# A matrix-vector product on DVE or on TensorE, and the order of the first loads, in a decoder block with a product-key expert layer

**Trace summary.** One profiled execution on the slowest core, in us unless ns is written; L12 is line 12 of the kernel. 1 busy time (PEld: TensorE's weight loads), 2 busy tenths in 40 slices (PEclk: granted clock), 3 DMA queues, 4 the chain that ended last, 5 costly groups with the idle time before them and its releaser, 6 DMA issues.

```text
span 1829.3 us, 28046 instructions
## 1 busy us (share of the span) xinstructions
PE 1493.4 (82%) x8406; PEld 1019.4 (56%) x8406; DVE 1314.5 (72%) x2818; ACT 667.9 (37%) x1721; POOL 638.1 (35%) x553
## 2 busy tenths in 40 slices
PE   6898877678983598988888888897988888889884
PEld 6567444556873465555555555555655555555552
DVE  1123332576887778988888898898888987877876
ACT  0112222222118945455444544545444544011011
POOL 0000000000002034554555546455464454655562
PEclk9997889798995699999999999998999999999998
DMA  8832002111442258988989889898898988999995
GB/s 304 336 107 72 1 12 92 58 57 60 138 146 97 92 211 301 388 318 333 357 306 367 330 300 380 301 377 318 298 390 311 360 342 292 411 358 362 410 365 226
DMA packets 131990, 470.28 MB, mean 257 GB/s; under 512 B 14545, under 2 KB 16337, under 8 KB 131793
## 3 DMA queue, kind: packets, MB, share of 16 engines
q0 software_dynamic: 73728, 268.47, 38.5%
q1 hardware_dynamic: 57184, 197.27, 29.2%
q10 hardware_dynamic: 1008, 3.67, 0.5%
HBM read 465.16 MB, written 4.19 MB: 257 GB/s over the span
## 4 chain that ended last, share of the span: by engine, by line
DVE 36%; PE 20%; issue 14%; DMA 14%; DVEq 8%; ACT 4%; POOL 3%; SPq 1%; ACTq 0%; POOLq 0%
DVE x_sb L1222 10%; DMA work<-in_down,staged 8%; DVE work L1209 7%; PE mm L1339 6%; DVE W L1189 5%; PE mm L1357 4%; DVEq L1188 4%; PE mm L1397 4%; PE mm L1444 4%; DMA work<-in_up,staged 3%; ACT W L754 2%; DVE W L1184 2%; DMA wring<-in_w_ada 1%; POOL work L570 1%; DMA x_sb<-in_x 1%
## 5 line engine op out<-in xcount | busy, mean ns | idle before, releaser
L1493 PE MATMUL mm<-h2T,wring 128*128 128x256 f32 x2048 | 465.4, 381 | 13.0 <-ACT work L773 13.0
L1493 PEld LDWEIGHTS mm<-h2T,wring 128*128 128x128 f32 x2048 | 390.1, 191 | 122.3 <-issue 74.7
L570 POOL DMA_INDIRECT work<-in_down,staged x256 | 300.5, 1174 | 239.4 <-DVE work L1209 159.2
L570 POOL DMA_INDIRECT work<-in_up,staged x256 | 302.0, 1180 | 218.6 <-DVE x_sb L1222 152.0
L754 ACT ACTIVATE W<-iota,W 128x128 bf16<-128x128 f32 x928 | 284.0, 387 | 256.9 <-DVE W L1183 256.8
L1222 DVE SCALAR_TENSOR_TENSOR x_sb<-work,x_sb 128x1024 f32<-128x1024 f32 x256 | 328.8, 1284 | 33.3 <-DMA work<-in_up,staged 7.6
L1209 DVE CUSTOM_DVE_ANT_0 work<-work,x_sb 128x1024 bf16<-128x1024 f32 x256 | 302.6, 1222 | 67.4 <-DMA work<-in_down,staged 66.1
L1485 PE MATMUL tr<-W 128*128 128x32 bf16 x3072 | 98.7, 179 | 148.4 <-ACT W L758 140.6
L1485 PEld LDWEIGHTS tr<-W 128*128 128x128 bf16 x3072 | 90.4, 98 | 178.4 <-ACT W L758 162.7
L1504 PE MATMUL sc<-wring,work 128*128 128x512 f32 x256 | 147.6, 706 | 26.4 <-DVE work L1228 25.5
L1504 PE MATMUL sc<-h2T,work 128*128 128x512 f32 x256 | 130.0, 632 | 26.7 <-DVE work L1228 26.6
(11 more groups left out here) (211 smaller groups left out, 1688.1 us busy)
## 6 DMA issues: line engine op xcount, KB each, us to landing
wring<-in_down_tiles SPq DMA_DIRECT2D x128, 512.0 KB, 8.5
wring<-in_up SPq DMA_DIRECT2D x64, 512.0 KB, 6.8
h2T<-in_up SPq DMA_DIRECT2D x64, 512.0 KB, 4.9
wring<-in_w_ada SPq DMA_DIRECT2D x48, 512.0 KB, 4.5
wring<-in_w_query SPq DMA_DIRECT2D x32, 512.0 KB, 3.3
W<-in_w_in SPq DMA_DIRECT2D x3, 2048.0 KB, 17.7
W<-in_w_out SPq DMA_DIRECT2D x1, 4096.0 KB, 12.7
work<-in_down,staged POOLq DMA_INDIRECT x256, 8.9
```

What stands on the lines that cost most here:

```text
L570: nc.gpsimd.indirect_dma_start(ring[:, r % RING], None, table, bass.IndirectOffsetOnAxis(ap=staged[:, side, r:r + 1], axis=0),).then_inc(a ...
L1493: last = T.matmul(mm[:, bank, 0:DT], tile_down[slot][:, k], h2T[:, 0, k], start=(k == 0), stop=(k == KD - 1))
```

**Starting point.**

| | before |
|---|---|
| median of 3 runs | 1831.22 us (1829.61 to 1832.15) |
| span of the profiled execution | 1829.3 us |
| PE busy | 1493.4 us, 82% |
| DVE busy | 1314.5 us, 72% |
| ACT busy | 667.9 us, 37% |
| POOL busy | 638.1 us, 35% |
| DMA, mean over the span | 257 GB/s |

**Task.**

```python
c_act = silu(c)                                  # c: [1, 1024]
mod = c_act @ w_ada + b_ada                      # [1, 6*1024]
sh1, sc1, gt1, sh2, sc2, gt2 = split(mod, 6)
h = rms_norm(x, g_pre_mix) * (1 + sc1) + sh1     # x: [512, 1024]
y = hybrid_mixer(h, w_in, ..., w_out)            # attention and spatial gating, then @ w_out
x = x + gt1 * rms_norm(y, g_post_mix)
h = rms_norm(x, g_pre_ffn) * (1 + sc2) + sh2
y = peer_ffn(h, w_query, sub_keys, expert_down, expert_up)
x = x + gt2 * rms_norm(y, g_post_ffn)
```

**Patch.** w_ada is laid out with one output element in each partition (1,024 inputs along it). c is loaded as a row repeated over all partitions, and each chunk is one multiply-and-accumulate instruction of DVE that leaves 128 elements of the modulation as a column. The two row vectors are made from their columns by a diagonal matrix and one matmul with ones for each half. x is loaded whole ahead of w_in, w_out behind all chunks of w_ada, and three stages stand elsewhere in the list.

```diff
 # steps()
         if s == 0:
-            out.append(("ADA_ROW", GT1))
+            out += [("ADA_COL", GT1), ("ADA_ROW", GT1), ("ADA_COL", SH2)]
         if s == 1:
-            out += [("ADA_COL", SH2), ("ADA_COL", SC2)]
+            out += [("ADA_COL", SC2), ("ADA_COL", GT2)]
...
 # SyncE
-            sp.dma_start(col[:], cols).then_inc(consts_in, 16)
-            sp.dma_start(x_sb[:, 0], x[0:P, :]).then_inc(x_in, 16)
+            sp.dma_start(c_full, c_row.partition_broadcast(P)).then_inc(first_in, 16)
+            sp.dma_start(col[:], cols).then_inc(first_in, 16)
+            sp.dma_start(x_sb[:, 0], x[0:P, :]).then_inc(x_in[0], 16)
+            for n in range(2 * KD):
+                chunk(n, w_ada[n])
             sp.dma_start(ident[:], ident_in).then_inc(consts_in, 16)
+            for b in range(1, NB):
+                sp.dma_start(x_sb[:, b], x[b * P:(b + 1) * P, :]).then_inc(x_in[b], 16)
...
-            sp.dma_start(yn, rows[D:2 * D].partition_broadcast(P)).then_inc(consts_in, 16)
-            for n in range(2 * KD):
-                chunk(n, w_ada[n])
             for c, (first, n) in enumerate(PROJ):
                 sp.dma_start(win_sb[:, :, first:first + n],
...
-            sp.wait_ge(x_in, 16)
-            for b in range(1, NB):
-                sp.dma_start(x_sb[:, b], x[b * P:(b + 1) * P, :]).then_inc(x_in, 16)
-                sp.wait_ge(x_in, 16 * (b + 1))
+            sp.dma_start(wsT, w_s).then_inc(consts_late, 16)
+            for n in range(2 * KD, 6 * KD):
+                chunk(n, w_ada[ada_order[n // KD] * KD + n % KD])
             sp.dma_start(wout_sb, w_out.rearrange("(k p) n -> p k n", p=P)).then_inc(wout_in, 16)
-            for n in range(2 * KD, 5 * KD):
-                chunk(n, w_ada[n])
...
-            for n in range(KD):
-                chunk(5 * KD + 2 * HP + n, w_ada[GT2 * KD + n])
...
 # ScalarE
-            act.wait_ge(consts_in, 16 * N_CONSTS)
-            nc.scalar.activation(c_act[:], col[:, COL_C:COL_C + KD], ACT.Silu).then_inc(c_ready, 1)
+            act.wait_ge(first_in, 32)
+            nc.scalar.activation(c_full, c_full, ACT.Silu).then_inc(c_ready, 1)
...
 # VectorE, ada_col
-                for half in range(2):
-                    bank, turn = MM["ada", v, half]
-                    dve.wait_ge(mm_full[bank], turn + 1)
-                    link(V.tensor_tensor(square, mm[:, bank, :].rearrange("p (m n) -> p m n", m=4),
-                                         ident[:].unsqueeze(1).broadcast_to([P, 4, P]), ALU.mult))
-                    dve.sem_inc(mm_free[bank], 1)
-                    link(V.tensor_reduce(m[:, half * 4:(half + 1) * 4], square, AX_X, ALU.add))
+                for k in range(KD):
+                    n = ada_chunks[0]
+                    ada_chunks[0] += 1
+                    w = wring[:, n % WRING].rearrange("p k n -> p (k n)")
+                    dve.wait_ge(chunk_in[n % WRING], 16 * (n // WRING + 1))
+                    V.tensor_tensor_reduce(out=w, in0=w, in1=c_full, scale=1.0, scalar=0.0, op0=ALU.mult,
+                                           op1=ALU.add, accum_out=m[:, k:k + 1]).then_inc(chunk_used, 1)
+                dve.wait_ge(chunk_used, ada_chunks[0])
...
 # VectorE, ada_row
-                    link(V.tensor_tensor(gain[:, cols_], mm[:, bank, :], gain[:, cols_], ALU.add))
+                    V.tensor_tensor(square.rearrange("p (m n) -> p m n", m=4),
+                                    mod[:, v * KD + 4 * half:v * KD + 4 * half + 4].unsqueeze(2)
+                                    .broadcast_to([P, 4, P]),
+                                    ident[:].unsqueeze(1).broadcast_to([P, 4, P]), ALU.mult).then_inc(diag_ready, 1)
+                    dve.wait_ge(mm_full[bank], turn + 1)
+                    link(V.tensor_tensor(gain[:, cols_], mm[:, bank, :], gain[:, cols_], ALU.mult))
...
 # TensorE
-            def modulation(v, m, left):
-                bank, turn = MM["ada", v, m // 4]
-                if m % 4 == 0:
-                    fill(MM, mm_free, ("ada", v, m // 4))
-                w = chunk()
-                for k in range(KD):
-                    last = T.matmul(mm[:, bank, m % 4 * P:(m % 4 + 1) * P], left[:, k], w[:, k],
-                                    start=(k == 0), stop=(k == KD - 1))
-                last.then_inc(chunk_used if m % 4 < 3 else mm_full[bank], 1)
+            def gain_row(v, ones_, square):
+                for half in range(2):
+                    bank = fill(MM, mm_free, ("ada", v, half))
+                    pe.wait_ge(diag_ready, 2 * (v == GT2) + half + 1)
+                    T.matmul(mm[:, bank, :], ones_, square, start=True, stop=True).then_inc(mm_full[bank], 1)
...
-            for piece in range(GT2_PIECES):
-                for m in range(piece * KD // GT2_PIECES, (piece + 1) * KD // GT2_PIECES):
-                    modulation(GT2, m, c_rows2)
...
+            with pe.Fori(0, BATCHES // 4, 1) as i:
+                for m in range(4):
+                    gate_products(i * 4 + m, m % 2)
+            gain_row(GT2, ones2, diag2)
```

More of the change, by code:

```diff
@@ L53 @@
 QT = TILES // QUARTERS
-GT2_PIECES = 4
 BATCH = 8
@@ L65 @@
 WRING = 6
-ADA_CHUNKS = 6 * KD
 SH1, SC1, GT1, SH2, SC2, GT2 = range(6)
-COL_C, COL_BADA, COL_G1, COL_G2, COL_GOUT, N_COLS = 0, 8, 56, 64, 72, 80
+COL_BADA, COL_G1, COL_G2, COL_GOUT, N_COLS = 0, 48, 56, 64, 72
 TK_IN_W = {NB - 2: (0, 1), NB - 1: (4, 5)}
@@ L127, in matmul_uses @@
     for stage, b in steps():
-        if stage in ("ADA_COL", "ADA_ROW"):
+        if stage == "ADA_ROW":
             out += [("ada", b, half) for half in range(2)]
@@ L143, in chunk_signals @@
     for stage, b in steps():
-        if stage in ("ADA_COL", "ADA_ROW"):
-            for half in range(2):
[L146 to L151, removed]
+        if stage == "ADA_COL":
+            for m in range(KD):
+                counted += 1
+                out.append((None, counted))
         elif stage == "Q":
@@ L172, in transpose_uses, with hybrid_block @@
     return bank_turns(out)
-def hybrid_block(nc, x, cols, rows, w_ada, w_in, w_s, b_s, sinks, w_out, w_query, keys, down, up,
+def hybrid_block(nc, x, cols, c_row, rows, w_ada, w_in, w_s, b_s, sinks, w_out, w_query, keys, down, up,
                  down_tiles, cos_tab, sin_tab, masks, ident_in, iota_in, out):
@@ L237, in hybrid_block @@
         h2T = sb("h2T", [P, 2, KD, 2 * P])
-        c_rows = h2T[:, 0, :, 0:P]
+        c_full = h2T[:, 0, 0:4].rearrange("p k n -> p (k n)")
         rope_cs = h2T[:, 1].rearrange("p k n -> p (k n)")[:, 0:2 * NB * HD].rearrange(
@@ L274, in hybrid_block @@
         diag = pT.rearrange("p j h n -> p (j h n)")[:, 0:4 * P]
+        ones = pT.rearrange("p j h n -> p (j h n)")[:, 4 * P:5 * P]
         wsT = take(SGU_H * P).rearrange("p (h n) -> p h n", h=SGU_H)
@@ L292, in hybrid_block @@
         zeros = weights[:, TRING - 1, 0:P]
-        c_rows2 = weights.rearrange("p r t -> p (r t)").rearrange("p (k n) -> p k n", k=KD)
+        diag2 = weights.rearrange("p r t -> p (r t)")[:, 0:4 * P]
+        ones2 = weights.rearrange("p r t -> p (r t)")[:, 4 * P:5 * P]
         ident = sb("ident", [P, P])
         col = sb("col", [P, N_COLS])
-        mod = sb("mod", [P, 4 * KD])
+        mod = sb("mod", [P, 6 * KD])
         bs_sb = sb("bs_sb", [P, SGU_H])
         sink_sb = sb("sink_sb", [P, QH])
-        c_act = sb("c_act", [P, KD])
         halves = sb("halves", [P, 4])
@@ L328, in hybrid_block @@
         y_bank = [[sc[:, 0], sc[:, 1]], [att_ps[:], sgu_ps[:]]]
+        first_in = sem("first_in")
         consts_in = sem("consts_in")
-        x_in = sem("x_in")
+        consts_late = sem("consts_late")
+        x_in = [sem(f"x_in{b}") for b in range(NB)]
         win_in = [sem(f"win_in{c}") for c in range(len(PROJ))]
@@ L342, in hybrid_block @@
         tr_free = [sem(f"tr_free{i}") for i in range(2)]
-        c_rows_ready = sem("c_rows_ready")
         c_ready = sem("c_ready")
+        diag_ready = sem("diag_ready")
         mod_ready = sem("mod_ready")
@@ L444, in linker @@
             return link
-        N_CONSTS = 13
+        N_CONSTS = 10
         block = ctx.enter_context(nc.Block())
@@ L452, in _ @@
             USED = chunk_signals(MM)
+            ada_order = [b for stage, b in steps() if stage == "ADA_COL"]
             def chunk_free(n):
@@ L477, in _ @@
             sp.dma_start(sink_sb[:], sinks.partition_broadcast(P)).then_inc(consts_in, 16)
-            sp.dma_start(wsT, w_s).then_inc(consts_in, 16)
-            sp.dma_start(ln_rows, rows[4 * D:4 * D + 2 * SGU_W].partition_broadcast(P)
+            sp.dma_start(ln_rows, rows[2 * D:2 * D + 2 * SGU_W].partition_broadcast(P)
                          .rearrange("p (a n) -> p a n", a=2)).then_inc(consts_in, 16)
             sp.dma_start(gain1, rows[0:D].partition_broadcast(P)).then_inc(consts_in, 16)
-            sp.dma_start(yn, rows[D:2 * D].partition_broadcast(P)).then_inc(consts_in, 16)
-            for n in range(2 * KD):
-                chunk(n, w_ada[n])
```

(84 more changed lines are left out.)

**Effect.** New time over old: 0.9769, so faster.

The changed kernel takes 1787.62 us (median of four runs, 1784.36 to 1792.98) against 1830.41 us before: a ratio of 0.9769 (95% interval 0.9749 to 0.9789), or 42.8 us less. Forecast were 1804 us and a range of 1795 to 1815, so the gain was 1.6 times what was expected.

The account below looks back on a forecast made before the run. The prediction took the serial chain up to block 0's softmax to set the end, so gains there stay. Its terms, 23 + 3 - 2 + 2 = 26 us, gave 1804 us, between 1795 and 1815.

Parts of the forecast that it names:

- the largest term: Last 16 chunks before block 0's softmax: 23 us less with their products on DVE.
- 3 less 2: Before block 1's projection: 3 us won by an earlier start, 2 us lost to TensorE's lower clock after idling.
- The last 16 chunks ahead of the softmax: Before block 0's softmax: DVE ends them near 134, not 155.3, about 21 us, plus 2 us for masked reductions.
- The start: Block 0's projection ends near 74, not 79.6; block 1's scaling comes near 96, not 99: 3 us.
- The 16 chunks between the projections of blocks 0 and 1: Ahead of block 1's scaling: DVE takes 19.6 us plus some 4 us for the gate row, DMA delivering behind w_in.
- The stall for x: In block 0's projection: the wait for x that ended at 62.09 goes; no separate size given.
- The lower clock behind TensorE's idle time: After TensorE idles ahead of block 1's scaling: perhaps 2 us lost to a lower clock.
- The last gate vector: Late in the kernel: its 64 matmuls leave the chain, 3 to 5 us less 2 to 3 for the gain row: 2 us.
- The strongest way to slower: Late chunks and DVE's fixed order hold back block 1; both groups of 16 cost 15 us more: about 1835; slower 0.04.

**Why the prediction was wrong in size.**

The direction and the largest term were right; the gain was 42.8 us and not 26. Of the 38.1 us between the two profiled executions, 36.3 are won ahead of the softmax of the first block, and that is the main cause of the outcome. They have two sources. 23.8 us are won from the second half of block 1's projection to that softmax, since DVE works through the last 16 chunks beside TensorE. 12.5 us are won before it, where the forecast had 3 less 2, since nothing holds the loads back any more: they run at 411 GB/s while the first 16 chunks are worked through, where it was 282 to 329.

- **The last 16 chunks ahead of the softmax.** It was forecast that DVE starts them about a microsecond behind the beginning of that projection's second half and that 23 us fall away. The stretch went from 46.1 us (112.7 to 158.8) to 22.3 us (100.2 to 122.5), 23.8 us. With DVE made to wait for the projection's end it was 34.9 us. So 12.65 us are overlap of DVE with TensorE. The other 11.2 us are pace and less work: 16 chunks take 19.1 us in place of 28.6, and from their end to the softmax's first reduction it is 1.5 us in place of 3.5.
- **The start: the step that failed.** The forecast took 304 to 336 GB/s out of the kernel before, so that w_in would be complete at 60 to 66 us, the projection end near 74, and block 1 be scaled near 96 us, 3 us earlier than before. That rate was an average over stretches in which something held the loads back: in the kernel before they ran at 300 GB/s from 22 to 42 us, while TensorE took 1.8 to 1.9 us to empty each buffer of 0.52 MB, and at 199 from 58 to 68 us, while the blocks of x were loaded one after the other; in between, from 42 to 58 us, it was 380. With DVE, which can take a chunk every 1.15 us, the loads ran at 411 GB/s from 8 to 28 us, and their pace of 1.28 us a chunk became DVE's. The last of the first 16 chunks was issued by 22.0 us and not 36.6. Over the first 54 us the loads moved 369 GB/s, so the 20 MB were there at about 54 us, an estimate. The projection began at 41.8 us and TensorE worked through it without a wait until 67.7 us, 6.3 us ahead of the forecast.
- **How that is shown.** With all loads in the new order and the products left on TensorE, the projection ended at 76.3 us: the order alone gave 3.3 of the 11.9 us won by then. With other loads issued between those chunks, at the same pace of TensorE, the loads ran at 370 to 411 GB/s from 16 to 36 us, the projection began 5.9 us earlier and ended at 68.8 us, and the second half of block 1's projection began at 99.9 us, where the changed kernel has 100.2. So the 12.5 us need no product on DVE: it is enough that nothing holds the loads back. With the first products on DVE slowed to 1.88 us a chunk it began 6.6 us later and the kernel took 6.0 us more. That the new order by itself would bring 11.5 us by the softmax was expected of that experiment and was wrong; it brought 5.3.
- **The 16 chunks between the projections of blocks 0 and 1.** They were put at 19.6 us and 4 us for the row, begun behind the projection since the DMA would deliver them there. They took 26.1 us (58.0 to 84.1; the row alone 6.4 us, 68.4 to 74.8), but began 9.6 us before the projection's end, because their first chunk had landed by then. From that end to the scaling of block 1 it was 16.8 us (67.7 to 84.4) where the forecast has 22 (74 to 96), a second miss of 5.3 us. With w_out put back ahead of them they began at 67.9 us and the softmax came 11.1 us later. That w_out stood ahead of these chunks in the kernel before was not in the forecast at all, though the wait from 79.6 to 82.8 us behind it was in the trace.
- **The stall for x** was seen rightly: with only x moved ahead the softmax came 4.9 us earlier and the time was 1826.15 us, ratio 0.9975.
- **The lower clock behind TensorE's idle time** was put at 2 us, and that was right. TensorE stood idle for 10.4 us until 86.0 us, and from 86 to 100 us the granted clock was 0.88 in the mean, where the kernel before had 1.00 in the same work. From the scaling of block 1 to the second half of its projection it took 15.8 us in place of 13.7; 1.0 of the 2.0 us lies in the projection's first half (11.5 us in place of 10.5) and 0.6 in the transpositions ahead of it.
- **The last gate vector** was put at 2 us and gave 1.6 us (109.2 to 107.6 us between queries and experts).
- **The strongest way to slower**, DVE holding back block 1 in its fixed order, did not come about: DVE's work for block 1 begins at 84.4 us where it was 99.0.
- **Sums.** The forecast's own terms give 74 + 19.6 + 4 = 97.6 us for the scaling of block 1 and not 96, and 26 us off 1831.2 is 1805. It also called 1.22 us for a product about the pace of the loads, which it had put at 1.6 us; measured, a chunk came every 1.28 us.

What stays open: the medians differ by 4.7 us more than the two profiled executions. From the first matmul of the experts to the end it took 1184.2 us in the profile of the kernel before and in that of the changed kernel, but 1178.7 to 1179.6 us in the three altered forms of the changed kernel, and 1181.6, 1182.7 and 1184.1 us in the three with the products on TensorE. Nothing of the change lies there. The profiled execution of the changed kernel was the slowest of its runs and those of its altered forms were the fastest of theirs, so it may be the scatter from run to run; no run was made to show it. Open for the same reason is why the medians rose by 15.4 us with w_out put back and by 16.1 us with DVE made to wait for the projection, while the softmax moved by 11.1 and 11.4 us.

**What to carry to other kernels.**

A DMA rate read from a profile is only a limit if nothing throttles the queue: look whether the issuing engine waited for a free buffer in that stretch, and cost the new kernel at the rate of a stretch in which it did not (here 380 GB/s from 42 to 58 us stood in the trace of the kernel before). An engine that empties a short ring of buffers also times every load issued behind that ring in the same queue, so making it faster, or issuing the other loads between the ring's, moves all of them. Here the reordering alone did as much for the start as the faster engine. A matrix-vector product that keeps TensorE busy on a serial stretch can be worth moving even where the other engine is hardly faster, since it then runs beside the matmuls: 12.65 of the 23.8 us won there were overlap.

**What the runs showed of the hardware.**

- With nothing holding it back, a single queue moved 411 GB/s over 20 us, mostly in 0.5 MB loads from HBM, and 381 over the next 14, mostly in 2 MB loads. The Trainium skill, "DMA: Bandwidth & Descriptors", section "Where 436 GB/s comes from", puts loads from HBM at about 358 GB/s per core, half of what it gives for a stack of HBM, and the ceiling of the fabric at 435. By the first figure the 8.2 MB moved from 8 to 28 us would have taken some 23 us, an estimate; they took 20. With one core at work the rate was 411, between the two, and the measurement decides.
- An fp32 product of 128x128 by 128x128 shows as two matmul instructions of 112 to 119 ns start to start (28.60 us for 256), so a chunk of 1024x128 cost TensorE 1.8 to 1.9 us to multiply one vector. DVE needed 1.15 us where the chunks lay ready.
- DVE's accumulating instruction is followed by a read of the accumulator (84 ns); where no chunk is awaited they start every 1.15 us, less than the 1.22 us that one takes.
